# Cache copies that each wait for a weight block, in the pair stages of a decoder layer

## The chip, the cores and the metric

The kernel runs on the 8 cores of one Trainium2 chip (two dies, cores 0 to 3 and 4 to 7), one launch, no traffic between the cores. The metric is device time in microseconds of the slowest core. Each core has TensorE (PE, matmuls), VectorE (DVE), ScalarE (ACT), GpSimd (POOL) and SyncE (SP); DMA transfers are issued here by SP and POOL and carried by 16 DMA engines of the core.

## The reference, cut to what matters

One decoder layer for a prompt of 512 tokens and 8 samples of one token each:

```python
u = rms_norm(h, g_pre)
z = jnp.einsum('bsd,de->bse', u, w_in)      # 2048 -> 22528
qa, ka, va, za, qr, kr, vr, zr, ga, gb = jnp.split(z, split_points, axis=-1)
for g in range(N_GROUPS):                    # (window, dilation) = (128,1), (512,4), (2048,16)
    if win_caches is None:                   # the prompt
        o, l = dilated_band(q_g, k_g, v_g, DILATIONS[g], WINDOWS[g], slopes[g])
    else:                                    # the samples
        buf = win_caches[g]
        full = jnp.concatenate([buf, jnp.stack([k_g, v_g], axis=2)], axis=1)
        o, l = dilated_gather(q_g, full[:, :, 0], full[:, :, 1], past, ...)
        new_win.append(full[:, S:])          # the cache moved up by one row
ya = combine_groups(outs, lses) * silu(za)
yr = retention(...)                          # 8 heads of 256
merged = sigmoid(ga) * (ya @ w_a_out) + sigmoid(gb) * (yr @ w_r_out)
h = h + rms_norm(merged @ w_o, g_post)
```

The line that matters here is `new_win`: each sample's caches (127, 511 and 2047 rows of 8 KB) are returned one row further up. No arithmetic touches them.

## The kernel before, in words

Each core takes 64 of the 512 prompt tokens and one sample. All weights stream through every core: `BLOCKS` is one list of 238 blocks of 1 MB, and SP loads them in this order into a ring of 7 slots (`SLOTS`, line 358), each as soon as the block 7 places before it has been used by all its readers (lines 349 to 356). So at most 7 blocks are under way or waiting to be used.

Attention heads go in four pairs, p = 0 to 3 (the pair stages). A pair uses 20 blocks, in this order: `k0` of the first head (keys of all tokens, wide), three `vz` blocks, `k1` of the first head (near keys), the fourth `vz`, `k0` of the second head, three "later" blocks (queries of the next pair, `qk`, or retention queries, `qr`), `k1` of the second head, then `v0`, three later blocks, `v1` of the first head, and `v0`, two later blocks, `v1` of the second.

`k0` and `v0` are split first: ScalarE rounds a quarter block (line 863), VectorE subtracts to get the rest (line 1104), and PE multiplies both parts (lines 383, 384). ScalarE does this in its program's order. In pair p, it splits the second head's `k0` and only then evicts the value rows of pair p - 1 (lines 886 to 889), for which PE's value matmuls (line 524) wait; these stand behind the fourth `vz` block in PE's program. The other blocks are read by PE directly, and semaphore `s_wused` counts them; `used(kind, i)` is the wait for one of them.

POOL's program holds everything else that moves: at each pair three stores of keys (line 1601, behind `s_kev` and `s_owna`) and three of values (line 1612, behind `s_vev` and `s_vzt`), two broadcast rows in pair 1 (lines 1604, 1605), and the cache copies (line 1587). A copy moves 128 rows, or 127 at a window's end, from DRAM to DRAM. There are 21; `copy_rows(n)` issues the next n. Twelve of them lie at the pair stages: in pairs 1, 2 and 3 one at the start, one behind the first head's keys, one behind the key stores, and one behind the value stores. POOL's instructions run in program order, and so a wait holds up what is behind it.

Of the kernel before, what the change touches and what calls it, by code (L numbers as in the profile page):

```python
# [39 lines left out]
PAIRS = H // 2  # L40
# [62 lines left out]
def build(nc, w_main, w_kvc, x_t, x_n, x_o, g_row, gp_row, gr_row, vecs, p_t, cache0, cache1, cache2, state, c_ident, c_dist,  # L103
# [4 lines left out]
    def sem(name):  # L108
        return stack.enter_context(nc.semaphore(name))
# [125 lines left out]
    s_kev, s_vev, s_owna = sem("k_kept"), sem("v_kept"), sem("q_kept")  # L235
# [60 lines left out]
    def used(kind, i):  # L296
        return s_wused, direct_no[kind, i] + 1
# [7 lines left out]
    def loaded(b):  # L305
        i = index[b]
        return s_w[i % SLOTS], 16 * (i // SLOTS + 1)
# [18 lines left out]
    def squares(k):  # L326
        return (sq_a, sq_b)[k // 2 % 2][:, k % 2, :]
# [11 lines left out]
    @block.sync  # L339
    def _(sp):  # L340
        for i, b in enumerate(BLOCKS):
            if i in (0, 2, 4, 6):
                n = i // 2
                if n >= 2:
                    sp.wait_ge(s_ulo, 4 * (n - 1))
                sp.dma_start(x_in[:, n % 2, :, 0:T + 1], x_t[:, 4 * n:4 * n + 4, :]).then_inc(s_x[n], 16)
            if i >= SLOTS:
                last = BLOCKS[i - SLOTS]
                if last in split_no:
                    sp.wait_ge(s_lo, split_end(last))  # L350
                else:
                    sp.wait_ge(s_wused, direct_no[last] + 1)
                if last in tiled_no:
                    sp.wait_ge(s_fma, tiled_no[last] + 1)
                if i - SLOTS in WK_BLOCKS:
                    sp.wait_ge(s_kread, WK_BLOCKS.index(i - SLOTS) + 1)
            src = w_kvc[b[1]] if b[0] == "kvc" else w_main[shared_index[b]]
            sp.dma_start(ring[:, i % SLOTS, :], src).then_inc(s_w[i % SLOTS], 16)
# [1209 lines left out]
    @block.gpsimd  # L1568
    def _(pool):
        pool.dma_start(gpre, vecs).then_inc(s_gp, 16)  # L1570
        pool.dma_start(kdec, c_kdec).then_inc(s_c, 16)
        pool.dma_start(ident[:], c_ident).then_inc(s_c, 16)
        pool.dma_start(dist, c_dist).then_inc(s_c, 16)
        pool.dma_start(nslope, c_slope).then_inc(s_c, 16)
        pool.dma_start(sbias, c_sbias).then_inc(s_c, 16)
        pool.dma_start(pl[:], p_t).then_inc(s_c, 16)
        for pair in range(KD // 2):
            pool.wait_ge(s_sq, 2 * pair + 2)
            pool.tensor_tensor(squares(2 * pair), squares(2 * pair), squares(2 * pair + 1), ALU.add).then_inc(s_sqsum, 1)

        moves = [(g, a, min(a + 128, WIN[g] - 1)) for g in (2, 1, 0) for a in range(0, WIN[g] - 1, 128)]
        copied = [0]

        def copy_rows(n):

            for g, a, z in moves[copied[0]:copied[0] + n]:
                pool.dma_start(news[g][a:z], caches[g][a + 1:z + 1]).then_inc(s_copy, 16)
            copied[0] += n

        def both(p, n):  # L1590
            return kv_out[2 * p:2 * p + 2, :, n, :].rearrange("h p c -> p h c")

        for p in range(PAIRS):
            if p:
                copy_rows(1)
                pool.wait_ge(s_kev, 2 * p + 1)
                copy_rows(1)
            pool.wait_ge(s_kev, 2 * p + 2)
            pool.wait_ge(s_owna, p + 1)
            for n, src in ((0, k_t[:, :, A2:T + 1]), (2, k_t[:, :, K1 + OWN:K1 + NG1 + 1]), (4, k2_t)):  # L1600
                pool.dma_start(both(p, n), src).then_inc(s_kst, 16)
            if p == 1:
                pool.wait_ge(s_sqread, KD // 2)
                pool.dma_start(u_s, x_o[OWN:NC].broadcast_to([P, D])).then_inc(s_x2, 16)
                pool.dma_start(g_bc[:], g_row.broadcast_to([P, D])).then_inc(s_x2, 16)
            if p:
                copy_rows(1)
            pool.wait_ge(s_vev, 2 * p + 1)
            pool.wait_ge(s_vev, 2 * p + 2)
            pool.wait_ge(s_vzt, p + 1)  # L1610
            for n, src in ((1, v_t[:, :, A2:T + 1]), (3, v_t[:, :, K1 + OWN:K1 + NG1 + 1]), (5, v2_t)):
                pool.dma_start(both(p, n), src).then_inc(s_vst, 16)
            if p:
                copy_rows(1)

        pool.wait_ge(s_urest, KD)
        for g in range(G):
            rows = caches[g].rearrange("(m o) c -> m o c", o=DIL[g])[:, 0, :]
            pool.dma_start(cache_kv[:, g, :], rows).then_inc(s_cache, 16)

        pool.wait_ge(s_mfree, misc_no["values"] + 1)
        for b in range(TB):
            pool.dma_start(x_rows[:, b, :], x_n[:, b, :]).then_inc(s_xn, 16)
        pool.wait_ge(s_us, 2)
        pool.dma_start(decay, c_decay.rearrange("p (t c) -> p t c", t=TB)).then_inc(s_dec, 16)
        copy_rows(2)
        pool.wait_ge(s_st, 1)
        pool.dma_start(st_out, st).then_inc(s_stst, 16)
        pool.wait_ge(s_s, 4)
        pool.wait_ge(s_ufree, 1)  # L1630
        pool.dma_start(gret_bc[0:NC], gr_row.broadcast_to([NC, D])).then_inc(s_gret, 16)
        for n in (1, 5, 9):
            pool.wait_ge(s_pu, n)
            copy_rows(1)
        pool.wait_ge(s_pu, KD)
        pool.dma_start(r1, state).then_inc(s_r1, 16)
        def store_states(i):
            pool.wait_ge(s_rnew, i + 1)
            pool.dma_start(rs_out[:, 4 * i:4 * i + 4, :], r1[:, 4 * i:4 * i + 4, :]).then_inc(s_rst, 16)
        for i in range(3):  # L1640
            store_states(i)
        pool.wait_ge(*used("wv", 15))
        pool.dma_start(x_own[0:NC], x_o).then_inc(s_tail, 16)
        pool.dma_start(gpost_bc[0:NC], gp_row.broadcast_to([NC, D])).then_inc(s_tail, 16)
        store_states(3)
        for i in range(4):
            c = slice(i * CG, (i + 1) * CG)
            pool.wait_ge(s_gr, i + 1)
            pool.tensor_tensor(M[0:NC, c], M[0:NC, c], gated_r[0:NC, i % 2], ALU.add).then_inc(s_m, 1)
        for i in range(4):  # L1650
            c = slice(i * CG, (i + 1) * CG)
            if i == 1:
                pool.wait_ge(*loaded(("gate", 15)))
                copy_rows(4)
                assert copied[0] == len(moves)
            pool.wait_ge(s_pg, i + 1)
            pool.tensor_tensor(out_n[0:NC, c], out_n[0:NC, c], Y[0:NC, c], ALU.add).then_inc(s_out, 1)
            pool.wait_ge(s_out, i + 1)
            pool.dma_start(y_out[:, c], out_n[0:NC, c]).then_inc(s_yst, 16)
        pool.wait_ge(s_yst, 16 * 4)  # L1660
        pool.wait_ge(s_rst, 16 * 4)
        pool.wait_ge(s_stst, 16)
        pool.wait_ge(s_copy, 16 * len(moves))
        pool.wait_ge(s_kst, 16 * 3 * PAIRS)
        pool.wait_ge(s_vst, 16 * 3 * PAIRS)
# [131 lines left out]
```

## Time and profile before

| what | value |
|---|---|
| median of 3 runs | 1082.81 us (1081.38 to 1093.96) |
| profiled execution, span of its slowest core (3) | 1102.2 us |
| the other cores' spans | 1069.4 to 1097.2 us |
| PE busy, core 3 | 997.7 us (91%) |
| DVE, ACT, POOL busy | 61%, 27%, 6% |
| DMA moved | 295.98 MB, mean 269 GB/s |
| chain that ended last | PE 74%, DVE 12%, DMA 4%, ACT 3% |

For the profiled execution the page gives spans, from first to last instruction of a core, and no device time beside them. Times in the rows are microseconds from the start of a core's span. Busy time counts an engine's own instructions, not its waits. PEclk is the clock that TensorE was granted, as a share of full speed. The "DMA to landing" of a line is the time from the issue of a transfer to its last byte, as least, median and most.

### The profile page before, as it was taken

The page shows a single profiled execution, that of the slowest core. Times are in us where ns is not written, and L with a number is a line of the kernel's source. Part 1 is how long each engine was busy: PE and PEld are TensorE (multiplying, and loading weights), DVE is VectorE, ACT ScalarE, POOL GpSimd, SP SyncE. Part 2 cuts the span into 40 slices and gives each one's busy share as a digit, 9 for nine tenths or more (in the row PEclk, how much of TensorE's full clock was granted, in tenths as well). Part 3 has the DMA queues.
Part 4 walks back from the last instruction along what each step waited for, and adds up shares of the span by engine and source line. Part 5 has one row for each costly group of instructions (what it writes and reads, how often), then busy time and mean ns, then how long its engine had stood idle before and what let it go on. Part 6 is the DMA issues. An engine that isn't in the chain of part 4 may idle for free.

```text
span 1102.2 us, 15393 instructions; the slowest of 8 cores (1069.4 to 1102.2 us)
## 1 busy us (share of the span) xinstructions
PE 997.7 (91%) x5302; PEld 647.6 (59%) x5302; DVE 667.8 (61%) x970; ACT 302.7 (27%) x530; POOL 65.1 (6%) x95
## 2 busy tenths in 40 slices
PE   3699999999799999899497699998999999889985
PEld 1277888788678887766354364453445555545442
DVE  4875555633646636266676827567512556999795
ACT  3411121110111111112222100003113425778684
POOL 3100000101000100000000010000000000000002
PEclk9889999999799999899899768887899999999998
DMA  8968879999799999967299859967798989999987
GB/s 263 313 232 273 245 207 246 279 250 269 208 272 297 215 293 255 292 213 269 88 327 341 312 186 268 354 234 231 257 267 290 318 278 305 330 344 330 315 306 167
DMA packets 40955, 295.98 MB, mean 269 GB/s; under 512 B 5193, under 2 KB 5217, under 8 KB 8477
## 3 DMA queue, kind: packets, MB, share of 16 engines
q1 hardware_dynamic: 36384, 253.78, 72.0%
q0 software_dynamic: 4496, 41.22, 15.0%
q8 instruction: 44, 0.72, 0.3%
q14 instruction: 31, 0.25, 0.1%
HBM read 290.49 MB, written 26.48 MB: 288 GB/s over the span
## 4 chain that ended last, share of the span: by engine, by line
PE 74%; DVE 12%; DMA 4%; ACT 3%; issue 3%; DVEq 2%; ACTq 1%; POOL 0%; SPq 0%; POOLq 0%
PE ps L427 9%; PE ps L383 9%; PE ps L384 8%; PE ps L440 8%; PE ps L606 5%; PE ps L370 5%; PE ps L699 5%; PE ps L711 4%; DMA weight_blocks<-w_main 4%; DVE weight_parts L1104 3%; PE ps L397 3%; PE ps L398 3%; PE ps L399 3%; ACT weight_parts L863 2%; DVE sample_products_wide L1129 2%
## 5 line engine op out<-in xcount | busy, mean ns | idle before, releaser
L1104 DVE TENSOR_TENSOR weight_parts<-weight_blocks,weight_parts 128x512 fp32r<-128x512 f32 x304 | 208.8, 713 | 193.8 <-ACT weight_parts L863 183.0
L863 ACT ACTIVATE weight_parts<-weight_blocks 128x512 fp32r<-128x512 f32 x304 | 184.6, 628 | 322.0 <-PE ps L384 117.2
L427 PE MATMUL ps<-weight_blocks,hen_ret_scores_then_proj 128*64 128x512 f32 (+1 forms) x640 | 131.9, 546 | 14.1 <-DVEq L1146 14.1
L384 PE MATMUL ps<-scaled_input_high,weight_parts 128*128 128x258 f32 x512 | 135.6, 286 | 0.0
L383 PE MATMUL ps<-scaled_input_high,weight_parts 128*128 128x256 f32 x512 | 135.0, 284 | 0.0
L1129 DVE SCALAR_TENSOR_TENSOR sample_products_wide<-weight_blocks,hen_ret_scores_then_proj,sample_products_wide 128x1024 f32<-128x1024 f32 x90 | 118.3, 1314 | 6.3 <-issue 2.4
L440 PE MATMUL ps<-weight_blocks,t_then_gate_products_odd 128*64 128x512 f32 x384 | 107.9, 697 | 5.3 <-ACT scaled_input L995 3.9
L383 PEld LDWEIGHTS ps<-scaled_input_high,weight_parts 128*128 128x128 f32 x512 | 98.6, 193 | 0.0
L384 PEld LDWEIGHTS ps<-scaled_input_high,weight_parts 128*128 128x128 f32 x512 | 98.1, 192 | 0.0
L427 PEld LDWEIGHTS ps<-weight_blocks,hen_ret_scores_then_proj 128*64 128x64 f32 x640 | 43.6, 143 | 67.0 <-issue 53.8
L383 PE MATMUL ps<-scaled_input_low,weight_parts 128*128 128x256 f32 x256 | 79.2, 309 | 0.0
L384 PE MATMUL ps<-scaled_input_low,weight_parts 128*128 128x258 f32 x256 | 73.2, 286 | 0.0
L1129 DVE SCALAR_TENSOR_TENSOR t_then_gate_products_odd<-weight_blocks,t_then_gate_products_odd 128x1024 f32<-128x1024 f32 x45 | 57.8, 1285 | 16.9 <-DMA weight_blocks<-w_main 11.3
L383 PEld LDWEIGHTS ps<-scaled_input_low,weight_parts 128*128 128x128 f32 x256 | 49.2, 192 | 26.8 <-issue 26.8
L397 PE MATMUL ps<-weight_parts,stationary_u_yr_h 128*65 128x512 f32 x128 | 51.5, 402 | 14.2 <-DVE weight_parts L1104 12.0
L440 PEld LDWEIGHTS ps<-weight_blocks,t_then_gate_products_odd 128*64 128x64 f32 x384 | 27.9, 153 | 58.3 <-issue 58.0
L1129 DVE SCALAR_TENSOR_TENSOR gate_products_even<-weight_blocks,t_then_gate_products_odd,gate_products_even 128x1024 f32<-128x1024 f32 x45 | 57.8, 1285 | 6.3 <-issue 4.3
L370 PEld LDWEIGHTS ps<-hen_ret_scores_then_proj,weight_blocks 128*128 128x128 f32 x512 | 58.5, 191 | 3.6 <-issue 3.6
L370 PE MATMUL ps<-hen_ret_scores_then_proj,weight_blocks 128*128 128x129 f32 x512 | 60.3, 275 | 0.0
L606 PE MATMUL ps<-weight_blocks,_then_absorbed_then_tail 128*65 128x256 f32 x256 | 56.1, 380 | 0.2 <-issue 0.2
L699 PE MATMUL ps<-_then_absorbed_then_tail,scaled_input 128*128 128x512 f32 (+3 forms) x128 | 53.7, 567 | 0.0
L699 PEld LDWEIGHTS ps<-_then_absorbed_then_tail,scaled_input 128*128 128x128 f32 x128 | 35.3, 315 | 27.8 <-issue 26.6
(261 smaller groups left out, 1302.3 us busy)
## 6 DMA issues: line engine op xcount, KB each, us to landing
weight_blocks<-w_main SPq DMA_DIRECT2D x234, 1024.0 KB, 9.6
_then_absorbed_then_tail<-x_t SPq DMA_DIRECT2D x4, 1026.0 KB, 10.2
weight_blocks<-w_kvc SPq DMA_DIRECT2D x4, 1024.0 KB, 10.1
es_then_rows_then_states<-x_n POOLq DMA_DIRECT2D x4, 1024.0 KB, 13.4
es_then_rows_then_states<-cache POOLq DMA_DIRECT2D x3, 1024.0 KB, 13.7
new<-cache POOLq DMA_DIRECT2D x3, 1016.0 KB, 19.6
es_then_rows_then_states<-state POOLq DMA_DIRECT2D x1, 2048.0 KB, 8.8
rs_out<-es_then_rows_then_states POOLq DMA_DIRECT2D x4, 512.0 KB, 3.8
```

Of the source, the lines that this page charges most:

```text
L370: mm = pe.matmul(out, w[:, k, :], u_near[:, k, :], start=(k == 0), stop=(k == KD - 1))
L383: pe.matmul(ps[:, bank, 0:256], w, u[:, k, 0:256], start=first, stop=last)
L384: mm = pe.matmul(ps[:, bank + 1, 0:T - 254], w, u[:, k, 256:T + 2], start=first, stop=last)
L397: pe.matmul(out, stat(1, k), hi, start=(k == 0), stop=False)
L427: mm = pe.matmul(ps[s * OWN:(s + 1) * OWN, bank, 0:width], u_near[:, k, OWN:2 * OWN], w[:, kk, s * width:(s + 1) * width], start=(k == 0), ...
L440: mm = pe.matmul(bank_of(q)[s * OWN:(s + 1) * OWN], u_own[:, k, 0:OWN], w[:, kk, s * CG:(s + 1) * CG], start=(k == 0), stop=(k == KD - 1))
L606: mm = pe.matmul(out[0:NC, (j // 2) * RK:(j // 2 + 1) * RK], qp[:, k, h, :], w[:, kk, :], start=(k == 0), stop=(k == KD - 1))
L699: mm = pe.matmul(seen(ps[:, 2 + b, :], b), U[:, k, b:T:TB], qp[:, k, :, 0:OWN].rearrange("p h (r q) -> p h r q", q=TB)[:, :, :, b:TB], sta ...
L711: mm = pe.matmul(seen(ps[:, 2 + d % 4, :], b), x_rows[:, b, d * P:(d + 1) * P], seen(pr[:, b, :], b), start=(b == 0), stop=(b == TB - 1))
L863: act.activation(parts[:, 0, p % PARTS, :], slot(b)[:, (p % 4) * CG:(p % 4 + 1) * CG], ACT.Copy).then_inc(s_hi, 1)
L1104: dve.tensor_tensor(parts[:, 1, p % PARTS, :], slot(SPLIT[p // 4])[:, (p % 4) * CG:(p % 4 + 1) * CG], parts[:, 0, p % PARTS, :].bitcast(F3 ...
L1129: dve.scalar_tensor_tensor(out=acc, in0=w[:, kk, :], scalar=u_k, in1=acc, op0=ALU.mult, op1=ALU.add)
```

## The change

The four copies of a pair each get a wait of their own, for a weight block of that pair to be used by PE, and move in POOL's program to where these waits stand. The first copy waits for the second `vz` block, the second for `k1` of the first head, the third for the fifth later block, the fourth for `v1` of the first head. Their count in the pairs stays twelve.

```diff
+        def copy_after(kind, i):
+            pool.wait_ge(*used(kind, i))
+            copy_rows(1)
+
         for p in range(PAIRS):
             if p:
-                copy_rows(1)
-                pool.wait_ge(s_kev, 2 * p + 1)
-                copy_rows(1)
+                copy_after("vz", 4 * p + 1)
+                copy_after("k1", 2 * p)
             pool.wait_ge(s_kev, 2 * p + 2)
...
+            later = [("qk", 8 * p + 8 + i) for i in range(8)] if p < PAIRS - 1 else [("qr", i) for i in range(8)]
             if p:
-                copy_rows(1)
+                copy_after(*later[4])
+                copy_after("v1", 2 * p)
             pool.wait_ge(s_vev, 2 * p + 1)
...
                 pool.dma_start(both(p, n), src).then_inc(s_vst, 16)
-            if p:
-                copy_rows(1)
```

POOL's program before, from the key stores of pair 1 to the key stores of pair 2 (`new<-cache` is a copy, `kv_out` a store of keys at line 1601 or of values at 1612, `x_o` and `g_row` the two broadcast rows):

```order
L1601 DMA kv_out<-tion_then_absorbed_then_tail 128x2x65 x2
L1604 DMA e_row_then_decay_then_gate_b<-x_o 128x2048 [waits squares_read]
L1605 DMA ret_queries_then_gate<-g_row 128x2048
L1587 DMA new<-cache 16x16384
L1612 DMA kv_out<-tion_then_absorbed_then_tail 128x2x65 [waits v_kept,vz_kept]
L1612 DMA kv_out<-tion_then_absorbed_then_tail 128x2x65 x2
L1587 DMA new<-cache 16x16384 x2
L1587 DMA new<-cache 16x16384 [waits k_kept]
L1601 DMA kv_out<-tion_then_absorbed_then_tail 128x2x65 [waits k_kept,q_kept]
```

And the same place now, where the stores have lines 1604 and 1617 and the rows 1607 and 1608:

```order
L1604 DMA kv_out<-tion_then_absorbed_then_tail 128x2x65 x2
L1607 DMA e_row_then_decay_then_gate_b<-x_o 128x2048 [waits squares_read]
L1608 DMA ret_queries_then_gate<-g_row 128x2048
L1587 DMA new<-cache 16x16384 [waits direct_weights_used] x2
L1617 DMA kv_out<-tion_then_absorbed_then_tail 128x2x65 [waits v_kept,vz_kept]
L1617 DMA kv_out<-tion_then_absorbed_then_tail 128x2x65 x2
L1587 DMA new<-cache 16x16384 [waits direct_weights_used] x2
L1604 DMA kv_out<-tion_then_absorbed_then_tail 128x2x65 [waits k_kept,q_kept]
```

One copy has moved from behind the value stores of the pair to ahead of them, and all four have a wait on the used weights (`direct_weights_used`) where one had a wait and three had none. The x2 rows are two copies with a wait each. The other engines' programs are the same.

## Rows read from the trace of the kernel before

**Rows 1.** Cores: span, mean granted TensorE clock of each.

```profile
core 3: 1102.2 us, clock 0.931
core 4: 1080.9 us, clock 0.955
```

**Rows 2.** Windows, core 3: length, PE, PEld, DVE, ACT, POOL busy, PEclk, DMA share, GB/s.

```profile
160.00:252.00 92.00, 92.00 (x702) 75.23 (x701) 47.82 (x75) 14.09 (x27) 6.48 (x11) 1.00 1.00 264
252.00:278.50 26.50, 26.50 (x224) 22.72 (x222) 5.66 (x13) 0.66 (x2) 3.25 (x5) 1.00 1.02 230
278.50:285.80 7.30, 0.02 (x2) 0.05 (x1) 2.84 (x4) 3.43 (x7) 0.00 (x0) 0.66 0.76 241
285.80:294.60 8.80, 8.80 (x41) 8.80 (x42) 7.90 (x12) 0.47 (x1) 0.00 (x0) 0.50 0.59 183
```

**Rows 3.** Waits, core 4, 160 to 500 us: total, times, longest.

```profile
PE ps L524 <- ACTq L889: 7.0, 1, 7.0
...
PE ps L512 <- DVEq L1240: 1.6, 1, 1.6
```

**Rows 4.** Chain, core 3, 250 to 300 us: start, us, what.

```profile
252.25 29.69 DMA weight_blocks<-w_main
...
285.79 2.36 PE ps L524 x10
```

**Rows 5.** Timeline of POOL, core 3: start, us, instruction, count [idle before].

```profile
214.83 0.51 POOL L1587 DMA_DIRECT2D new<-cache  x1
255.59 2.27 POOL L1612 DMA_DIRECT2D kv_out<-_then_absorbed_then_tail  x3 [40.25 <-DVEq L1240]
257.86 1.03 POOL L1587 DMA_DIRECT2D new<-cache  x2
...
359.84 2.18 POOL L1612 DMA_DIRECT2D kv_out<-_then_absorbed_then_tail  x3 [39.62 <-DVEq L1240]
...
454.28 0.74 POOL L1612 DMA_DIRECT2D kv_out<-_then_absorbed_then_tail  x1 [36.61 <-DVEq L1240]
```

**Rows 6.** Line 1587, core 3, 257.8 to 258.8 us: both copies.

```profile
DMA to landing us min/median/max: 18.3/21.2/24.1
```

**Rows 7.** Line 358, core 0, 248.8 to 249.1 us: the same block there.

```profile
DMA to landing us min/median/max: 12.0/12.0/12.0
```

**Rows 8.** Timeline of TensorE, core 3, 226 to 286 us.

```profile
228.50 3.74 PE L370 MATMUL ps<-hen_ret_scores_then_proj,weight_blocks 128*128 128x129 f32 x32
...
251.92 0.36 PE L383 MATMUL ps<-scaled_input_low,weight_parts 128*128 128x256 f32 x1
...
263.22 1.95 PE L427 MATMUL ps<-weight_blocks,hen_ret_scores_then_proj 128*64 128x256 f32 x16
...
271.21 3.74 PE L370 MATMUL ps<-hen_ret_scores_then_proj,weight_blocks 128*128 128x129 f32 x32
```

**Rows 9.** Line 1587, core 3, 297 to 298 us: one copy.

```profile
DMA to landing us min/median/max: 12.5/12.5/12.5
```

**Rows 10.** Line 1587, core 3, 214.8 to 215 us: one copy.

```profile
DMA to landing us min/median/max: 31.6/31.6/31.6
```

**Rows 11.** Line 358, core 3, 219 to 219.3 us: pair 2's first wide key block.

```profile
L358 SPq DMA_DIRECT2D weight_blocks<-w_main x1: 328/328/328, 219.2 to 219.2; - x1
...
DMA to landing us min/median/max: 27.5/27.5/27.5
```

**Rows 12.** Timeline of VectorE, core 3, 244 to 262 us.

```profile
247.48 0.69 DVE L1104 TENSOR_TENSOR weight_parts<-weight_blocks,weight_parts 128x512 fp32r<-128x512 f32 x1 [9.72 <-ACT weight_parts L863]
```

**Rows 13.** Line 358, core 4, 357.4 to 357.7 us: pair 3's second wide key block.

```profile
L358 SPq DMA_DIRECT2D weight_blocks<-w_main x1: 328/328/328, 357.5 to 357.5; - x1
...
DMA to landing us min/median/max: 11.7/11.7/11.7
```

**Rows 14.** Timeline of TensorE, core 4, 360 to 385 us.

```profile
368.47 1.95 PE L427 MATMUL ps<-weight_blocks,hen_ret_scores_then_proj 128*64 128x256 f32 x16
...
383.68 1.33 PE L524 MATMUL ps<-_then_absorbed_then_tail 128*128 128x64 f32 x10
```

## The prediction

> **What bounds the kernel now.** I read the cores first: the profiled execution is long on core 3, 1102.2 us, while core 4 on the other die has 1080.9 [rows 1]. The median of the three runs shown is 1082.8, so the execution lies 19.4 us above it. The stretch that the change touches looks alike on both cores: TensorE waits once, 7.3 us on core 3 (278.5 to 285.8) and 7.0 on core 4, there by name at line 524 [rows 2, 3]. So I work on core 3's clock and carry the difference over to 1082.8.
>
> Next the windows. From 160 to 252 us (pair 1 after its start) DMA is busy for all of the time and TensorE is too, 92.00 of 92 us [rows 2]. Both are at their limit, and weights come just in time. To 278.5 TensorE still never idles; then comes the wait, and in the 8.8 us behind it the granted clock is 0.50, that is 1.2 GHz instead of 2.4 [rows 2]. TensorE had just had nothing to do.
>
> The chain names the cause: from 252.25 it follows one weight block for 29.69 us, to 281.94, and TensorE goes on at 285.79 [rows 4]. The block is pair 2's second wide key block; I call it K. Between its landing and TensorE's next matmul are 285.79 - 281.94 = 3.85 us: ScalarE splits K's four parts and then evicts the value rows, for which TensorE waits. TensorE was ready at 278.5, so **K was due at 278.5 - 3.85 = 274.65** and is 7.3 late.
>
> What makes K late stands in POOL's timeline: two copies are issued in a row at 257.86 and, half of 1.03 us later, 258.37 [rows 5]. They land after 18.3 and 24.1 us [rows 6], at 276.2 and 282.5. **A copy is thus 6.3 us of DMA.** K lands between them. On core 0, where K was in front of the copies, it landed 12.0 us after its issue [rows 7].
>
> The stall's price: 7.3 us, and 8.8 us at half clock, which cost 4.4; 11.7 in all. By the distances of the value stores, pair 2 takes 359.84 - 255.59 = 104.25 us and pair 3 takes 454.28 - 359.84 = 94.44 [rows 5], 9.8 less. So 9.8 to 11.7 us are there to be had, 0.9 to 1.1% of the time, and nothing else: TensorE's next wait in the pairs is 1.6 us long and hangs on VectorE [rows 3].
>
> **The change, part by part.** No copy, byte or weight block goes away. Pairs 1 to 3 issue twelve copies before and after (the last of them came behind pair 3). Each now has a wait of its own. I call them A (behind the second vz block), B (the first head's near keys), C (the fifth later block) and D (the first head's near values).
>
> *A.* In pair 2 the second vz block is used at 263.22 + 1.95 = 265.2 [rows 8], so A is issued 7.3 us after the time of the old two. A lone copy lands 12.5 us after its issue [rows 9]; with 6.3 of it moving, it starts 6.2 after the issue. A moves from 271.4 to 277.7.
>
> *D.* In pair 1 the near values are used at 228.50 + 3.74 = 232.2 [rows 8], 23 us ahead of the value stores at 255.59. But POOL's queue is backed up there by the sample row, the norm row and C. The copy in C's place was issued at 214.83 [rows 5] and needed 31.6 us [rows 10], to 246.4. C is issued a few microseconds later now and waits for the same two rows. So D moves right behind C, from 246.4 to 252.7, and ahead of K.
>
> *B and C.* B's trigger in pair 2 is over at 271.21 + 3.74 = 275.0 [rows 8], so B starts at 281, behind K. C's place in the queue is as before. Neither changes K's sum.
>
> *Waits.* Behind B and D on POOL stand the key and value stores, and nothing else. The triggers of B and D are matmuls from which the stores' own sources are made, so they come before the stores' waits in any case: 0 us. A and B of a pair are now issued 275.0 - 265.2 = 9.8 us apart. In pair 1 TensorE has no wait to start with, and a copy takes 6.3 us, so both fit: 0, with one copy's 6.3 as the other bound.
>
> *The sum for K.* Before, five copies are ahead of it: three in pair 1 and the two in a row. Without those two it lands at 281.94 - 12.6 = 269.3. D adds 6.3: **275.6**, 0.95 late. But A starts at 271.4, which is 4.2 us ahead of this, and if all of it goes first, K lands at 281.9 as before. Then again five copies are in front, D for the one and A for the other. So K lands between 275.6 and 281.9. I take the upper half, 278.8 to 281.9, because K landed with the copies where it met them. Its middle gives 1.6 us, no clock is won back, and the time is 1082.8 - 1.6 = **1081.2**, own range 1078 to 1084.
>
> *The block before K* is pair 2's first wide key block, issued at 219.2, landed after 27.5 us at 246.7 [rows 11], when D starts. If D goes first, it is there at 253.0. VectorE had its first part ready at 247.48 + 0.69 = 248.2 [rows 12], 1.5 behind the landing; TensorE wants it at 251.92 [rows 8]. So it may be 2.6 us late, and 4.4 more if the clock falls. These 7.0 us are covered by the 7.3 that TensorE would wait for K otherwise. Where K is in time, the cover is gone, and this is what is late next.
>
> **Rivals.** *K passes.* K needs so little when A starts that it lands at 275.6. The stall is then 1 us and the clock doesn't fall: 6.4 + 4.4 = 10.8 gained, 1072. If the early stall of 2.6 shows, 1075; if the clock falls there too, 1079. For it: core 0, where K came before the copies. Against it: A starts 4.2 us ahead of K's end. The Trainium skill (DMA: Bandwidth & Descriptors, section Queues, rings and completion order) says that an engine takes turns between its queues packet by packet, which would let K's last packets through between those of A. By that rule the time is this rival's. The trace agrees in part only: K landed before the second copy, but behind the first.
>
> *A later block is late (slower).* In pair 3 core 4 has its block of the same place at 357.5 + 11.7 = 369.2 [rows 13]. TensorE starts the value matmuls at 383.68 [rows 14], so it was due at 379.8: 10.6 us of slack, with both old copies behind it. Now D of pair 2 is ahead of it, 375.5. A of pair 3 is issued at 368.47 + 1.95 = 370.4 [rows 14] and starts at 376.6. If the block is over 1.1 us later than this sum, A gets in too: 12.6 against 10.6, 2.0 us of stall and 4.4 of clock on top of the old ones, 1089. The 1.1 us decide.
>
> *The early stall shows and K's stays.* The 7.0 us exceed their cover when K comes in the middle of its bounds (stall 4.1): 2.9 more than the wait for K, 1083 to 1086.
>
> *The change doesn't do what it says.* C and D of pair 1 still move in a row, because the queue is backed up when they are issued. My sum holds this already.
>
> **The numbers.** The stall stays, 1078 to 1084: 0.43. K passes, 1071 to 1079: 0.32. Early stall, 1083 to 1086: 0.12. Late block in pair 3, 1087 to 1091: 0.13. The range 1072 to 1089 leaves out the ends of the second and the last, under 2 in 10 with what I have not thought of. The largest gain in the rows is 1.1%, so over 2% either way, which is about what a measurement of this kernel can tell from no change, takes a cause outside them: faster 0.02, same 0.95, slower 0.03.
>
> **What would show it.** Right: TensorE's wait at line 524 in pair 2 is there, 4 to 7 us, K lands at 279 to 282 beside A, and D of pair 1 at 252 to 254. K passes: that wait is under 2 us, and pair 2 takes 95 us between value stores. Slower: a new wait in pair 3 on the cores that have little slack. I am wrong altogether if a copy on its own costs much less than 6.3 us of DMA, or if TensorE waits for a block in pair 1.

## The result: slower by 0.7%, and the profile after

Over 20 runs of each, the changed kernel takes 1.0071 times the time before, 95% interval 1.0037 to 1.0105. On the median that the prediction started from, that is 1082.8 x 1.0071 = 1090.5 us, 7.7 more, where 1081.2 and a range to 1089 were forecast. That is under the 2% at which a kernel is called slower, but its whole interval lies above 1. The profiled execution of the changed kernel took 1091.33 us. One die is sometimes disturbed for a whole run, and the ratios leave such runs out; beside each ratio I give the **quiet span**, the mean over the eight cores of a core's median span in runs in which its own clock and its neighbour's were undisturbed (both above 0.944), against the kernel before on the same chip (standard error 0.5 to 1.3 us).

The page of after begins and, in its part 4, sums up the chain that ended last:

```profile
span 1089.8 us, 15402 instructions; the slowest of 8 cores (1071.6 to 1089.8 us)
...
PE 58%; DMA 16%; DVE 13%; DVEq 4%; ACT 4%; issue 3%; ACTq 1%; POOL 0%; SPq 0%; POOLq 0%
```

Before, the chain of core 3 had 4% of DMA and 74% of PE; this one is core 0's. On core 4 alone the weight blocks' share of the chain went from 5.7% to 12.3%: more of the span now hangs on transfers. Core 4 has nearly the same clock in both traces, so I compare it first [rows 1]:

```profile
core 0: 1089.8 us, clock 0.952
...
core 4: 1086.9 us, clock 0.953
```

Core 4 is 1086.9 - 1080.9 = 6.0 us longer. The waits of its TensorE from 160 to 480 us (engine, line, what released it; total, times, longest) answer to [rows 3]:

```profile
PE ps L512 <- DVEq L1240: 5.9, 1, 5.9
PE ps L524 <- ACTq L889: 5.4, 1, 5.4
PE ps L689 <- DVEq L1249: 1.2, 1, 1.2
```

The wait at line 524, on which the whole prediction was built, went from 7.0 to 5.4 us. The wait at line 512, of which the prediction said that there is nothing else to be had, went from 1.6 to 5.9. It stands at the end of pair 3: TensorE transposes value rows, and they are there only when VectorE has evicted the last value sums. TensorE's timeline shows it, core 4 of the kernel before:

```profile
448.11 3.73 PE L370 MATMUL ps<-hen_ret_scores_then_proj,weight_blocks 128*128 128x129 f32 x32
453.44 1.07 PE L512 MATMUL ps<-ident,_then_absorbed_then_tail 128*128 128x128 f32 x8 [1.59 <-DVEq L1240]
...
462.21 0.79 PE L689 MATMUL ps<-weight_parts,scaled_input_low 128*128 128x512 f32 x1 [1.20 <-DVEq L1249]
```

and of the changed one:

```profile
445.76 3.73 PE L370 MATMUL ps<-hen_ret_scores_then_proj,weight_blocks 128*128 128x129 f32 x32
455.36 1.94 PE L512 MATMUL ps<-ident,_then_absorbed_then_tail 128*128 128x128 f32 x8 [5.86 <-DVEq L1240]
...
468.21 0.79 PE L689 MATMUL ps<-weight_parts,scaled_input_low 128*128 128x512 f32 x1 [1.20 <-DVEq L1249]
```

These rows are core 4's whole account. TensorE comes to line 512 at 451.85 before and at 449.50 now, 2.35 us earlier. It waits 5.86 - 1.59 = 4.27 longer. From line 512 to 689 it needs 462.21 - 453.44 = 8.77 before and 468.21 - 455.36 = 12.85 now, for the same work: the eight transposes take 1.94 us instead of 1.07, as at 1.2 GHz. That is 4.08. The sum is -2.35 + 4.27 + 4.08 = **6.0**, the difference of the spans. The windows of 445 to 480 us (columns as in [rows 2]) say it of the clock; core 4 before:

```profile
445.00:480.00 35.00, 32.21 (x175) 25.52 (x174) 14.32 (x24) 5.55 (x11) 2.71 (x4) 0.85 0.95 261
```

and after:

```profile
445.00:480.00 35.00, 27.94 (x134) 23.54 (x132) 11.00 (x20) 6.04 (x12) 2.23 (x3) 0.71 0.79 219
```

The granted clock is 0.71 where it was 0.85.

The other cores differ among themselves. Cores 0, 1 and 4 to 7 had a clock of 0.952 to 0.964 in both traces, and their spans changed by +20.4, +6.3, +6.0, +7.5, +9.0 and -7.2 us, 7.0 in the mean. Line 689 starts 7.0 us later on them in the mean as well, so the loss is there by then. Of it, 0.1 is a later arrival at line 512 (from 6.1 us earlier on core 7 to 4.8 later on core 0), 2.9 the longer wait, and 4.1 the work from line 512 to 689. The ratio says 7.7. The wait itself is 4.1 us in the mean of all eight cores (2.5 to 5.9), where it was 1.6 on each.

**Why VectorE is late.** The chain of core 4, 438 to 470 us (start, us, what), begins with a transfer:

```profile
420.74 25.94 DMA weight_blocks<-w_kvc
...
446.82 0.64 ACT weight_parts L863
...
449.52 1.28 DVE sample_products_wide L1129
```

It is the first block behind the pairs, kvc(0) for short. It landed at 446.68, and before, on the same core, at 425.4 + 18.1 = 443.5, although it was issued 4.7 us later there. And VectorE does its program in order. Here is its timeline, core 4 of the kernel before:

```profile
444.34 0.69 DVE L1104 TENSOR_TENSOR weight_parts<-weight_blocks,weight_parts 128x512 fp32r<-128x512 f32 x1 [6.41 <-ACT weight_parts L863]
444.95 2.64 DVE L1129 SCALAR_TENSOR_TENSOR sample_products_wide<-weight_blocks,hen_ret_scores_then_proj,sample_products_wide 128x1024 f32<-128x1024 f32 x2
447.79 1.29 DVE L1104 TENSOR_TENSOR weight_parts<-weight_blocks,weight_parts 128x512 fp32r<-128x512 f32 x2 [0.19 <-issue]
...
452.09 0.42 DVE L1203 TENSOR_TENSOR _then_absorbed_then_tail<-ps,_then_absorbed_then_tail 128x256 f32<-128x256 f32 x1 [1.20 <-PE ps L370]
```

and of the changed one:

```profile
447.55 0.69 DVE L1104 TENSOR_TENSOR weight_parts<-weight_blocks,weight_parts 128x512 fp32r<-128x512 f32 x1 [12.81 <-ACT weight_parts L863]
...
454.02 0.42 DVE L1203 TENSOR_TENSOR _then_absorbed_then_tail<-ps,_then_absorbed_then_tail 128x256 f32<-128x256 f32 x1
```

Line 1104 splits kvc(0), which nobody needs yet; line 1203 is the last value eviction, for which TensorE stands. The splits are written first. Before, the eviction still had to wait 1.20 us for TensorE: the splits were done in time. Now VectorE idles 12.81 us for kvc(0), with the eviction behind it. From the block's landing to TensorE's start it is 455.36 - 446.68 = 8.68 us. So **kvc(0) has a due time too**: before, 453.44 - 8.68 = 444.76, and it landed at 443.5, 1.3 us ahead. Now it is 449.50 + 1.59 - 8.68 = 442.41, and it landed 4.27 late. That this equals the longer wait follows from how the 8.68 was taken. What is measured by itself is the slack of 1.3 us before; the experiments test the rest. The Trainium skill (PSUM — Partial Sum Buffer, section Engine vs sequencer instructions) says that the queues of ScalarE, VectorE and GpSimd are strictly first in, first out; the 12.81 us that VectorE stood with an eviction behind the split agree.

**Why kvc(0) is late.** POOL's timeline, core 4 after:

```profile
416.93 0.53 POOL L1587 DMA_DIRECT2D new<-cache  x1 [2.37 <-PE ps L427]
430.16 0.52 POOL L1587 DMA_DIRECT2D new<-cache  x1 [12.70 <-PE ps L370]
455.65 0.77 POOL L1617 DMA_DIRECT2D kv_out<-_then_absorbed_then_tail  x1 [24.98 <-DVEq L1240]
```

The copy of 430.16 is pair 3's D. It landed after 12.3 us, at 442.5, 4.2 us ahead of kvc(0), which had been issued 9.4 us before it. In the kernel before it was issued here, behind the value stores and behind kvc(0)'s landing:

```profile
456.17 0.52 POOL L1587 DMA_DIRECT2D new<-cache  x1
```

TensorE is 2.35 us ahead, and by the prediction's estimate the copy is 6.3 us of DMA: 443.5 - 2.35 + 6.3 = 447.4, against 446.68 measured.

### The profile page after: what moved, and what is told of

Same layout as the page of the kernel before. It is cut to its first block, busy times and chain, and to the rows that moved or that the text cites. A ratio compares the mean times of both kernels' runs of the same rounds, so it can differ in the third digit from the quotient of the medians.

```text
span 1089.8 us, 15402 instructions; the slowest of 8 cores (1071.6 to 1089.8 us)
## 1 busy us (share of the span) xinstructions
PE 983.9 (90%) x5302; PEld 648.5 (60%) x5302; DVE 668.4 (61%) x970; ACT 302.0 (28%) x530; POOL 65.6 (6%) x95
## 4 chain that ended last, share of the span: by engine, by line
PE 58%; DMA 16%; DVE 13%; DVEq 4%; ACT 4%; issue 3%; ACTq 1%; POOL 0%; SPq 0%; POOLq 0%
DMA weight_blocks<-w_main 12%; PE ps L427 6%; PE ps L383 5%; PE ps L440 5%; PE ps L606 5%; PE ps L384 5%; DVE weight_parts L1104 4%; PE ps L711 4%; PE ps L370 3%; PE ps L397 3%; PE ps L699 3%; PE ps L399 3%; PE ps L398 3%; DMA weight_blocks<-w_kvc 2%; ACT weight_parts L863 2%
## 5 line engine op out<-in xcount | busy, mean ns | idle before, releaser
L440 PE MATMUL ps<-weight_blocks,t_then_gate_products_odd 128*64 128x512 f32 x384 | 96.1, 630 | 5.7 <-ACT scaled_input L995 3.9
L397 PE MATMUL ps<-weight_parts,stationary_u_yr_h 128*65 128x512 f32 x128 | 53.2, 416 | 14.9 <-DVE weight_parts L1104 12.6
L398 PE MATMUL ps<-weight_parts,stationary_u_yr_h 128*65 128x512 f32 x128 | 53.0, 414 | 0.0
L399 PE MATMUL ps<-weight_parts,stationary_u_yr_h 128*65 128x512 f32 x128 | 52.7, 412 | 0.0
```

The lines of the kernel that those rows point to most:

```text
L397: pe.matmul(out, stat(1, k), hi, start=(k == 0), stop=False)
L398: pe.matmul(out, stat(0, k), hi, start=False, stop=False)
L399: pe.matmul(out, stat(0, k), lo, start=False, stop=last).then_inc(s_split, 1)
L440: mm = pe.matmul(bank_of(q)[s * OWN:(s + 1) * OWN], u_own[:, k, 0:OWN], w[:, kk, s * CG:(s + 1) * CG], start=(k == 0), stop=(k == KD - 1))
```

## The experiments

**1. The last copy, taken back and done alone.** The theory was that pair 3's last copy carries the loss. Its rivals were the early D of pairs 1 and 2, and the waits as such. *last_copy_back* is the changed kernel with

```diff
-                copy_after("v1", 2 * p)
+                if p < PAIRS - 1:
+                    copy_after("v1", 2 * p)
...
+            if p == PAIRS - 1:
+                copy_rows(1)
```

> The changed kernel with pair 3's last copy back behind the value stores; all other copies as changed. Theory L (the last copy's move alone costs the time: it goes ahead of the first kvc block, whose splits stand ahead of the last value eviction on VectorE): line 512's wait is back at 1.6 us and the time at 0.995 to 1.002 of before. Rival R (the lead is used up by all the copies that came earlier): line 512's wait stays over 3 us, time still 0.4 to 1.0% slower.

*last_copy_alone* is the kernel before, with its last copy moved to the new place and nothing else:

```diff
+            if p == PAIRS - 1:
+                pool.wait_ge(*used("v1", 2 * p))
+                copy_rows(1)
...
-            if p:
+            if p and p < PAIRS - 1:
                 copy_rows(1)
```

> The kernel before with only pair 3's last copy moved to behind the near values of the first head. Theory L: line 512's wait 4 to 5 us, slower by 0.4 to 1.0%. Rival R: wait under 2.5 us, within 0.2% of before.

*no_early_d* is the changed kernel with D behind the value stores in all three pairs, A, B and C as changed:

```diff
-                copy_after("v1", 2 * p)
...
+            if p:
+                copy_rows(1)
```

> The changed kernel with the fourth copy of every pair back behind the value stores, A, B and C with their waits. Theory L: line 512's wait 1.6 us. For pair 2: one copy in front of block K less on the way, so K lands 1 to 6 us earlier than in last_copy_back and the wait at line 524 is 0 to 4 us; time 0.990 to 1.000. Rival R: as before, 1.000, with the wait at line 524 unchanged since D behind the value stores and A then both stand ahead of K.

The changed kernel ran beside them once more:

> The changed kernel once more, beside the others on one chip. Both theories: slower than before by 0.4 to 1.0%, TensorE waits 4 us or more at line 512 behind pair 3 (1.6 before) and 3 to 6 us at line 524 in pair 2 as before.

| kernel | ratio (95%) | quiet span | wait at line 512, cores 0 to 7 |
|---|---|---|---|
| changed (after_again) | 0.9885 (0.972 to 1.005) | +5.0 | 4.8 3.7 1.6 3.5 3.0 1.6 2.4 1.6 |
| last_copy_alone | 0.9926 (0.9832 to 1.002) | +5.9 | 3.0 4.9 3.1 6.0 6.5 3.6 2.9 4.0 |
| last_copy_back | 0.9888 (0.9803 to 0.9973) | +1.6 | 1.6 on all, 1.7 on core 5 |
| no_early_d | 0.9963 (0.9827 to 1.0099) | -0.4 | 1.6 on all |

The ratios of this chip are no help: their intervals are 0.8 to 1.7% wide to either side, and all four lie below 1, the changed kernel's too. The quiet spans and the waits do tell the four apart. One copy at the new place, alone, brings the whole loss (+5.9) to a kernel without any other part of the change; in core 4's waits of last_copy_alone

```profile
PE ps L512 <- DVEq L1240: 6.5, 1, 6.5
```

and in those of last_copy_back

```profile
PE ps L512 <- DVEq L1240: 1.6, 1, 1.6
```

Taken back, 1.6 of 5.0 us stay, and with D back in pairs 1 and 2 as well nothing stays (-0.4; cores 6 and 7 stand on two runs each there). So some 2 us, near the error of the two spans, may belong to the early D of pairs 1 and 2. Two expectations missed: of the changed kernel's cores only one waited 4 us or more at line 512, and only one of no_early_d waited at line 524, but for 5.4 us, over the 4 allowed.

The table has a second lesson. In the changed kernel the three cores with 1.6 us at line 512 (2, 5 and 7) are those that waited 3.2, 2.5 and 2.5 us at line 524 earlier (core 2 in pair 3, the others for K). A core that loses its time there comes late to line 512, and kvc(0) is there. That is a tendency and no rule: in the profile of the result above all eight cores waited at both places.

**2. All copies out of the pairs.** If the stall at K is the copies' doing, it goes when none of them is in the pairs, and the time goes with it unless DMA is short elsewhere. *none_in_pairs* is the kernel before without its twelve copies in the pairs, and with

```diff
+        for m in range(12):
+            pool.wait_ge(*used(*(("qr", 11 + m) if m < 5 else wk_blocks(m - 5)[1])))
+            copy_rows(1)
```

> The kernel before with the twelve copies of the pairs moved behind them, one behind each block of the kvc and wk stretch. It bounds what placing copies can give in the pairs: no wait at line 524 or 512 over 1.6 us, pairs 94 to 95 us each, 0 to 5 us gained at 560 us. Theory S: the stretch behind has DMA to spare (0.6 busy), gain kept. Rival: the wk blocks come late there (the wait at line 734 grows by 5 us or more), gain lost or slower.

It took 1.0606 (1.0552 to 1.066) of the time before. The pairs did what they should: no wait at line 524 on any core, and the transposes of line 512 start at 441.5 on core 4, where they started at 453.4, and at 441.5 on core 0, where it was 447.6. But TensorE's waits on core 0 for weights behind the pairs, 160 to 700 us, are now

```profile
PE ps L734 <- DMA weight_blocks<-w_main: 58.3, 5, 22.9
```

where the kernel before has 11.8 us, in one wait. The stretch to which the copies went had less room than the pairs. On core 0 some 6 us are won in the pairs and 58.3 - 11.8 = 46.5 us of waits bought behind them; the places in the pairs are the better ones. The rest of the 6% goes with the clock (0.78 on core 0 from 480 to 620 us, 0.91 before); I did not take it apart. The run also says what the copies in the pairs had cost in the trace of before: 6 to 12 us by these two cores, which ran on another chip.

**3. VectorE's order.** If the wait at line 512 comes from the splits ahead of the eviction, an eviction ahead of the splits heals it with the copy left where it is. *values_first* put it ahead of the last splits only:

```diff
+            if p == PAIRS - 1:
+                probs(p)
+                vals(p, 1)
             split_until(split_end(next_big(p)) - 1)
```

> The changed kernel with one thing reordered on VectorE at the end of pair 3: the last value eviction and the probabilities' copy stand ahead of the splits of the first kvc block instead of behind. Theory L1 (the early copy costs only because VectorE's program holds the last values behind the kvc splits): the wait at line 512 is at most 1.6 us although the copy is still early, spans of undisturbed dies within 2 us of the kernel before (1066 on the chip of the last runs; the changed kernel had 1070). Rival L2 (TensorE runs short of blocks there itself): the wait goes, but as much shows at line 689 (kvc matmuls) or 427, spans still 4 us over before.

1.0045 (1.0002 to 1.0087), +5.8 us of quiet span, the wait 3.3 3.7 4.0 1.6 1.6 1.6 3.0 1.6. The edit does not do what I meant: two of kvc(0)'s four splits, with its sample products, are called in the loop ahead of that line and stayed in front. It decides nothing between the theories. Its control was the same edit in the kernel before:

> The same reorder in the kernel before. Under L1: the 1.6 us wait at line 512 shrinks, spans 0 to 2 us under before. Under L2: no change or 1 us slower, as the kvc splits now start behind the last near values and TensorE waits at line 689.

1.0004 (0.9958 to 1.0049), +2.1, so this order may cost something by itself (standard error about 1). *values_ahead* is the changed kernel with all four splits behind the eviction in pair 3:

```diff
-                split_until(split_end(("v0", 2 * p + 1)) + j + 1)
+                if p < PAIRS - 1:
+                    split_until(split_end(("v0", 2 * p + 1)) + j + 1)
...
+            else:
+                probs(p)
+                vals(p, 1)
+                split_until(split_end(next_big(p)))
```

> The changed kernel with all four kvc splits of the last pair behind the last value eviction on VectorE; values_first had left two of them, and a pair of sample products, in front. Theory L1: the wait at line 512 falls to 1.6 us on all cores although the copy is early, and undisturbed cores are within 2 us of before. Rival L2 (TensorE is short of blocks itself): spans stay 4 us or more over before and the wait shows at line 689 or 427.

and its control in the kernel before:

> The same full reorder in the kernel before. L1: wait at line 512 stays 1.6 us (the eviction itself), line 689 waits 1 to 3 us since the splits come later: 0 to 2 us slower. A gain would say that the reorder is good by itself and would weaken what values_ahead shows.

The changed kernel comes to 1.0001 (0.9978 to 1.0023), +2.2 us of quiet span; the control to 0.9994 (0.9973 to 1.0014), -0.4. The copy is still ahead of kvc(0), and the wait is 1.6 us on all eight cores. In the timeline of VectorE, core 4 of values_ahead, the eviction waits for TensorE again and the splits come behind it:

```profile
448.57 0.42 DVE L1203 TENSOR_TENSOR _then_absorbed_then_tail<-ps,_then_absorbed_then_tail 128x256 f32<-128x256 f32 x1 [5.53 <-PE ps L370]
...
449.77 2.50 DVE L1104 TENSOR_TENSOR weight_parts<-weight_blocks,weight_parts 128x512 fp32r<-128x512 f32 x4
```

Line 689, where a TensorE short of blocks would have shown, waits 1.2 us on every core as before; one core waits for a weight block, 4.1 us on core 0 at 337, in another place.

Taking either link away, the copy or the order, takes the wait away and with it all but some 2 us of the loss. These 1.6 to 2.2 us stand in all three runs that keep the early D of pairs 1 and 2 (last_copy_back twice, values_ahead) and not in no_early_d. Last_copy_back and no_early_d differ in that D alone, by 2.0 us with a standard error of some 0.8, so it is the likely cause; I did not follow it in a trace.

**4. A double dose.** *two_copies_there* is last_copy_alone with two copies at the new place, the second one taken from behind the pairs:

```diff
+                pool.wait_ge(*used("v1", 2 * p))
+                copy_rows(2)
...
-        copy_rows(2)
+        copy_rows(1)
```

> Double dose: the kernel before with two copies, not one, behind the first head's near values in pair 3 (the second is taken from the two behind the decay load). Theory L: 6.3 us more in front of the kvc block, wait at line 512 of 8 to 12 us (4 to 6 with one), undisturbed cores 10 to 15 us over before. Rival (a wait of its own, not the copy's bytes): as with one copy, 5 to 6 us over.

1.0123 (1.0089 to 1.0157), +12.2 us of quiet span, twice the 5.9 of one, though on another chip. The waits at line 512 are 8.0 7.4 7.2 10.6 8.6 9.8 7.6 9.0; core 4's is

```profile
PE ps L512 <- DVEq L1240: 8.6, 1, 8.6
```

The mean is 8.5. One copy had made the mean 4.25 (2.65 more than 1.6), the second makes it 4.25 longer again, as if part of the first had gone into the slack of kvc(0). By this the second copy is 4.3 us of delay, under the 6.3 of the prediction. Five cores also wait 3.9 to 6.3 us at line 524 in pair 3, as six do in before_values_ahead on this chip, which has those copies where the kernel before has them.

**5. K's stall from its other side.** On POOL's queue pair 1's third copy stands behind two broadcast rows, and lands with the weights of pair 2. *rows_early* is the kernel before with the rows loaded in pair 0:

```diff
-            if p == 1:
+            if p == 0:
                 pool.wait_ge(s_sqread, KD // 2)
```

> The kernel before with the sample row and the norm row (1 MB each) loaded in pair 0 instead of pair 1. Theory Q (the DMA queue that is backed up in pair 1 makes block K late): K lands 10 us or more earlier against its due time, no wait at line 524 in pair 2 on any core; in this chip's undisturbed dies, where that wait is 0 to 2.5 us, 0 to 3 us gained. Rival: DMA is full all through pairs 1 and 2, so the wait moves to pair 0 or stays, 0 us.

No core waits at line 524, and the quiet span is 1.5 us shorter. The ratio is 1.0101 (1.0045 to 1.0157), but from six runs; it is unclear. Nor do the missing waits show that the rows made K late: last_copy_alone, with the rows in pair 1, had none at line 524 in its profile either. *rows_early_abc* is no_early_d with the same edit, so the change's A, B and C without its D:

> The best parts together: A, B and C with their waits, the fourth copy behind the value stores in every pair, the sample and norm rows loaded in pair 0. Undisturbed cores 1 to 4 us under before, no wait at line 524 in pair 2 or 3 over 1 us. Rival: both parts only remove the same 0 to 3 us that this chip loses there, so no better than rows_early.

0.9931 (0.9894 to 0.9967), -3.2 us of quiet span. TensorE's waits in the pairs, core 0, 160 to 480 us, are all of these:

```profile
PE ps L512 <- DVEq L1240: 1.6, 1, 1.6
PE ps L689 <- DVEq L1249: 1.2, 1, 1.2
```

**6. Once more, on another chip.** What was still open was how much of the loss is the last copy's by a ratio. All four ran again, with nothing changed.

> The changed kernel, to stand beside the next two in one call. Theory L: 0.3 to 0.9% slower, line 512's wait 3 to 6 us.

> The changed kernel with its last copy put back. Theory L: 0.998 to 1.003. Rival R: within 0.2% of the changed kernel's ratio.

> The kernel before with the last copy of pair 3 moved and nothing else. Theory L: within 0.2% of the changed kernel's ratio. Rival R (the other eleven copies carry the loss): within 0.2% of before.

> The version that came out under both kernels (0.9931), once more in this company: 0.990 to 0.998.

| kernel | ratio (95%) | quiet span | wait at line 512, cores 0 to 7 |
|---|---|---|---|
| changed (after_third) | 1.0113 (1.0043 to 1.0182) | +6.5 | 1.6 1.6 4.0 4.2 7.5 4.3 2.3 4.3 |
| last_copy_alone_2 | none | +4.6 | 2.6 7.3 3.7 2.3 3.4 4.2 3.5 4.0 |
| last_copy_back_2 | 0.9995 (0.9951 to 1.0039) | +1.6 | 1.6 on all |
| rows_early_abc_2 | 0.9976 (0.9909 to 1.0043) | -1.9 | 1.6 on all |

The quiet spans repeat to within 1.5 us. The changed kernel is slower by ratio, and with its last copy back it is not. For the copy alone there is no ratio, so that half rests on the quiet spans and the waits of two chips. Of rows_early_abc the first ratio excludes 1 and the second doesn't; both spans are shorter, by 3.2 and 1.9 us. Whether it is better than rows_early (-1.5) is not shown.

## Why the prediction was wrong

**The step that failed** is the accounting of D and of what comes behind pair 3. The prediction wrote that "pairs 1 to 3 issue twelve copies before and after (the last of them came behind pair 3)", and left it in brackets: *D* was priced for pair 1 alone, at 246.4 to 252.7, and once more for pair 2 in a rival. Pair 3's D moved from 456.17 to 430.16, past kvc(0), and had no term. Every slower rival looked for the late block inside a pair. The first block of the next stage was on nobody's list, because no matmul in the pairs reads it. In place of that missing term the trace has 2.9 us more of wait and 4.1 of slower work in the mean of six cores, and this one copy moved alone brings 5.9 and 4.6 us of quiet span on two chips.

**The step that hid it** is the closing sentence on what bounds the kernel, that there is nothing else, as TensorE's next wait is 1.6 us and hangs on VectorE [rows 3]. That this wait is small says what it gives if it goes, not what it costs if it grows. VectorE's row at 452.09 had all that was wanted: 1.20 us idle for TensorE, and just ahead of it three rows on a block that had landed 8.6 us before. With a slack of 1.3 us against 6.3 of a copy, the sum is 5.0 us of added wait, and TensorE at half clock on top, since the clock fell at this place already with 1.6 us of wait (0.85). With the gain of 1.6 at K that would have been 1082.8 - 1.6 + 5.0 = 1086.2 with no clock lost, and about 1091 with as much again at half clock: slower. That this lands on the 1090.5 is in part luck: core 4's wait grew by 4.27 and not 5.0, and the 1.6 did not come, as told below.

**K's stall** stayed, as forecast. The wait at line 524 in pair 2 is 4.9 5.6 4.4 on cores 0 to 2 and 5.4 6.1 4.6 3.0 on cores 4 to 7, against "4 to 7 us"; core 3 has it in pair 3, 3.8. K landed on core 0 at 280.0 and A at 281.6, together as forecast; D of pair 1 at 251.8, against 252 to 254.

**The gain of 1.6 us at K** is a second term that missed. It shows on core 4, 7.0 to 5.4, but not over the cores. The wait went from 5.5 to 4.7 us in the mean of the eight, and grew by 1.0 to 1.1 on cores 1, 2 and 5. On core 0, where K had come before the copies, its first part was split at 260.99 and is now at 280.17, and 4.9 us of wait are new in pair 2. TensorE comes to line 512 no earlier than before, 0.3 us later in the mean of the eight. The prediction took its sum from cores 3 and 4, which with core 7 had the longest waits, and carried it over to the kernel.

**The rival "K passes"** came true on no core of this trace in full: core 7 is nearest, with K at 274.45, ahead of A at 277.39, and 3.0 us of wait. By the Trainium skill's rule (DMA: Bandwidth & Descriptors, section Queues, rings and completion order) each DMA engine takes turns between its queues packet by packet, which would let K's last packets through between A's. The trace agrees in part: K landed ahead of A, by 2.9 us on core 7 and by 1.5 on core 0, so the two shared the engines, but on core 0 K took 24.8 us all the same, issued 11 us before A, and TensorE waited 4.9.

**On other chips K's stall moves or is gone.** For example, two experiments have the copies of pairs 1 and 2 where the kernel before has them. In the profile of last_copy_alone no core waits at line 524; in that of before_values_ahead six do, 2.2 to 6.2 us, but in pair 3. The 9.8 to 11.7 us "to be had" were read from one execution, on one chip, of which the prediction had noticed that it lay 19.4 us above the median.

**The early stall.** Pair 2's first wide key block did come later: ScalarE starts to split it at 250.72 on core 0, where it had started at 235.29, and 7.4 us later in the mean of the eight cores. TensorE waited for its parts on cores 0, 2, 3 and 5, 0.3 to 1.7 us, where it had waited on none. The late block in pair 3 showed on one core: core 3's 3.8 us at line 524; before, core 0 had 3.7 there.

**"Waits: 0 us"** holds: no store of a pair was issued later than its own sources allowed.

## What to carry to other kernels

When a transfer moves, write down every block that it overtakes, up to the end of the stage and one past it, and for each its due time, traced through the engines that handle it in program order: a block that no matmul wants yet may stand, as a split, ahead of an eviction that one does want. A small wait on another engine is a joint with little slack, and is to be priced for growing as well as for going. Where DMA is full, a stall removed at one place can come back at another, as with the copies moved behind the pairs. And a stall read on two cores of one profile is to be looked up on the other six before it is priced.

## What the runs showed of the hardware

The longer wait at line 512 came with slower work behind it: 4.27 us of wait and 4.08 of work on core 4, 2.9 and 4.1 in the mean of six cores. With 1.6 us of wait the stretch of 445 to 480 us had a granted clock of 0.85 to 0.95, at most 10.5 us at 1.2 GHz. With 2.5 to 5.9 us it had 0.71 to 0.85, and not in the order of the waits: 0.71 with 3.8, 4.6 and 5.9 us, 0.85 with 2.5, 3.5 and 4.0. The 0.71 is at most 20.3 us at 1.2 GHz. The same eight transposes took 1.94 us on every core instead of 1.07. In values_ahead, with 1.6 us, the clock was 0.90 on core 4, and in last_copy_back 0.85.

A copy can pass a weight block that was issued before it, and the block pays. The copy in front of kvc(0) landed after 12.3 us, nearly as a lone copy did before (12.5) [rows 9]; the 1 MB block that it met had been issued 9.4 us earlier, landed 4.2 us behind it, and took 25.9 us instead of 18.1.
